# A hybrid decoder step on eight cores: position bias exponentials and attention table loads issued one stage earlier, four of them from another queue

**Trace summary.** How to read it: one execution, slowest core, us unless ns; L and a number is a source line. 1 busy time by engine, 2 the same in 40 slices (tenths; PEclk the granted TensorE clock), 3 DMA queues, 4 the chain that set the end, 5 groups by cost and what they waited for, 6 DMA issues and landing times.

```text
span 2645.5 us, 41881 instructions; the slowest of 8 cores (2626.7 to 2645.5 us)
## 1 busy us (share of the span) xinstructions
PE 2058.2 (78%) x12831; PEld 1097.4 (41%) x12969; DVE 1625.5 (61%) x2813; ACT 1355.0 (51%) x2709; POOL 534.3 (20%) x933
## 2 busy tenths in 40 slices
PE   6858649999688998895845289996878457799985
PEld 3323224444453444342313044445536246644454
DVE  3856938493447867475873876858455144295954
ACT  2454548474355757445544176756543222385843
POOL 3410102130001322010000022313001056431421
PEclk9868879999789999997977589998988655599997
DMA  8999983999932556483464256666587999766866
GB/s 248 212 137 173 122 137 127 197 204 176 143 120 98 182 170 227 147 204 81 128 137 140 67 173 210 214 205 240 153 191 156 215 303 331 249 213 209 239 205 208
DMA packets 136709, 482.15 MB, mean 182 GB/s; under 512 B 16051, under 2 KB 70621, under 8 KB 103059
## 3 DMA queue, kind: packets, MB, share of 16 engines
q1 hardware_dynamic: 77723, 322.12, 39.0%
q0 software_dynamic: 55744, 151.83, 30.5%
q10 hardware_dynamic: 3024, 5.51, 0.7%
HBM read 493.93 MB, written 156.33 MB: 246 GB/s over the span
## 4 chain that ended last, share of the span: by engine, by line
PE 48%; DVE 18%; DMA 12%; issue 11%; ACT 5%; SPq 4%; DVEq 1%; POOL 0%; ACTq 0%; POOLq 0%; another core or an unknown queue 0%
PE ps L1208 18%; PE ps L1886 11%; DMA wslot<-wsc 4%; DVE ffn_P_c0t L2036 4%; PE ps L1243 3%; PE ps L1494 2%; DVE ffn_P_act L2045 2%; DVE yT_P L1163 2%; DMA tile<-xp 2%; PE ps L1072 1%; DVE hT L1127 1%; PE ps L2247 1%; DMA y_p<-tile 1%; PE ps L2412 1%; PE ps L1389 1%
## 5 line engine op out<-in xcount | busy, mean ns | idle before, releaser
L1208 PE MATMUL ps<-hT,wslot 128*128 128x512 bf16 (+1 forms) x4680 | 911.7, 354 | 134.8 <-DMA wslot<-wsc 69.9
L1208 PEld LDWEIGHTS ps<-hT,wslot 128*128 128x128 bf16 x4760 | 438.7, 101 | 595.7 <-issue 162.2
L1997 ACT ACTIVATE ffn_P_c0t<-ps,ffnp 128x512 f32<-128x512 f32 x352 | 277.4, 788 | 78.6 <-DVE ffn_P_act L2045 78.5
L1886 PE MATMUL ps<-ffn_P_act,wslot 128*128 128x512 bf16 x1378 | 315.9, 383 | 2.2 <-issue 0.5
L2039 DVE SCALAR_TENSOR_TENSOR ffn_P_c0t<-ffn_P_up,ffnp,ffn_P_c0t 128x512 f32<-128x512 f32 x352 | 264.4, 751 | 37.3 <-DVE ffn_P_c0t L2036 0.9
L2036 DVE SCALAR_TENSOR_TENSOR ffn_P_c0t<-ffn_P_up,ffnp,ffn_P_c0t 128x512 f32<-128x512 f32 x352 | 262.3, 745 | 27.7 <-ACT ffn_P_c0t L1997 27.3
L1163 DVE TENSOR_TENSOR yT_P<-yT_P,rstd_post 128x512 f32<-128x512 f32 x128 | 86.4, 686 | 297.9 <-ACT rstd_post L1113 297.9
L1673 DVE SCALAR_TENSOR_TENSOR ev_P_cc<-ev_P_ub,cbp,ev_P_cc 128x512 f32<-128x512 f32 x360 | 252.7, 760 | 0.6
L1994 ACT COPY ffn_P_up<-ps 128x512 f32<-128x512 f32 x352 | 206.8, 587 | 40.1 <-PE ps L1208 39.7
L1886 PEld LDWEIGHTS ps<-ffn_P_act,wslot 128*128 128x128 bf16 x1408 | 138.6, 99 | 169.5 <-issue 8.7
L471 POOL DMA_DIRECT2D s_kv<-c x176 | 85.8, 488 | 515.1 <-PE ps L1448 221.6
(11 more groups left out here) (342 smaller groups left out, 2882.6 us busy)
## 6 DMA issues: line engine op xcount, KB each, us to landing
wslot<-wsc SPq DMA_DIRECT2D x198, 1024.0 KB, 7.4
s_kv<-c POOLq DMA_DIRECT2D x128, 510.0 KB, 9.5
od_S_cst<-c SPq DMA_DIRECT2D x48, 1024.0 KB, 7.9
wsc<-w_up POOLq DMA_DIRECT2D x20, 1024.0 KB, 67.0
s_kv<-c POOLq DMA_DIRECT2D x32, 504.0 KB, 9.0
wslot<-wsc SPq DMA_DIRECT2D x20, 768.0 KB, 8.4
wslot<-wsc SPq DMA_DIRECT2D x25, 512.0 KB, 5.6
wstage<-w_in_even SPq DMA_DIRECT2D x10, 1024.0 KB, 14.8
```

Of the source, the lines that this page charges most:

```text
L1208: mm = pe.e.matmul(ps[0:M, 0:T], lhsT=w[:, k, col0:col0 + M], rhs=N.hT[:, k, 0:T], start=(k == 0), stop=(k == 7))
L1886: mm = pe.e.matmul(N.down[o][:, 0:T], lhsT=w[:, j - k0, oc * 128:(oc + 1) * 128], rhs=B.act[:, j, :], start=(j == 0), stop=(j == 21))
L1997: act.e.activation(out=cd, in_=psv, func=AF.Identity, bias=N.ffnp[:, ch, prow + 3:prow + 4], scale=N.ffnp[:, ch, prow + 2:prow + 3]).then_inc(
```

**Old kernel.**

- time, median of 3 runs: 2668.02 us (2666.66 to 2787.32)
- profiled execution: time, span of the slowest core: 2647.02 us, 2645.5 us
- spans of the eight cores: 2626.7 to 2645.5 us
- busy share PE, DVE, ACT, POOL: 78%, 61%, 51%, 20%
- chain that ended last: PE, DVE, DMA, issue, ACT, SPq: 48%, 18%, 12%, 11%, 5%, 4%
- q1 (SyncE's DMA queue), q0 (GpSimd's), share of 16 engines: 39.0%, 30.5%

**Reference program.**

```python
for g, (window, dilation) in enumerate(((128, 1), (512, 4), (2048, 16))):
    J = window // dilation + 1
    bias = rel_bias[t5_bucket(dilation * arange(J)), g * 4:(g + 1) * 4]
    s = einsum('bqhd,bqjhd->bqhj', q, k_sel) + bias      # softmax over all three groups
    ...
```

**Modification.** The loads of the bias and of the one-hot matrix, the exponentials, the scratch and the loads of the odd layer's parameters move from the second group's even stage to the first's, with the loads of tables 0 to 7 behind them. The loads of tables 8 to 11 stay in the second group's even stage, but GpSimd issues them. GpSimd clears the scratch's sources before the stages begin.

```diff
-def sp_tables(N, sp):
+def load_tables(N, sp, tis):
     B, lu = N.par, N["st_lu"]
     sp.wait_ge(lu, "d")
-    for ti, t in enumerate(TABLES):
+    for ti in tis:
+        t = TABLES[ti]
         tp, sig = B.tp[ti], N.ld_tp[ti]
...
@@ pool_table_zeros
     pool.e.memset(B.dil[:], 0.0).then_inc(*up("dil"))
+    pool.e.memset(B.tp[11][:], 0.0).then_inc(*up(("tp", 11)))
@@ pool_tables
-    pool.wait_ge(N["st_lu"], "d")
-    pool.e.memset(B.tp[11][:], 0.0).then_inc(*up(("tp", 11)))
     pool.wait_ge(N["ld_late"], "all")
@@ sp_even
-    if (kind, g) == GROUPS[1]:
+    if (kind, g) == GROUPS[0]:
         sp_bias(N, sp)
     sp_load_w(N, sp, WNUM[place, "E4"])
...
     sp_load_w(N, sp, WNUM[place, "EO0"])
     if (kind, g) == GROUPS[0]:
         load_x(N, sp, "P", 1, range(2, 4))
-    if (kind, g) == GROUPS[1]:
         sp_odd_params(N, sp)
-        sp_tables(N, sp)
+        load_tables(N, sp, range(8))
     sp_load_w(N, sp, WNUM[place, "EO1"])
@@ pool_even
     if (kind, g) == GROUPS[1]:
-        pool_table_zeros(N, pool)
+        load_tables(N, pool, range(8, 12))
@@ pe_even, behind the gate matmuls
-    if (kind, g) == GROUPS[1]:
-        pe_bias(N, pe)
@@ pe_even, behind the matmuls of the head norms
+    if (kind, g) == GROUPS[0]:
+        pe_bias(N, pe)
     pe_ahead(N, pe, place)
@@ act_even, behind the gate exponentials
-    if (kind, g) == GROUPS[1]:
-        act_bias(N, act)
@@ act_even, behind the head norms
+    if (kind, g) == GROUPS[0]:
+        act_bias(N, act)
     act_ahead(N, act, place)
@@ pool_program
     pool_first_weights(N, pool, [7])
+    pool_table_zeros(N, pool)
     for kind, g, what, l in STAGES:
```

**After the run.** Change in run time: +0.71%.

The kernel became slightly slower: median 2684.53 us of five runs against 2666.66 us before, ratio 1.0071 with a 95% interval of 1.0054 to 1.0089, about 19 us. The forecast was 2657 us, 11 us faster.

A forecast was written before the change was run, and what follows sets the result against it. The prediction took SyncE's order of issue to bound the kernel where the change acts. Its terms, -29 + 16 + 2 = -11 us, gave 2657 us, 8 in 10 between 2636 and 2680.

The forecast's parts named there:

- SyncE is through with the moved work, and free for the weight blocks, at about 233.5 us: First group's even stage: moved work, 82.1 us on SyncE, starts behind activations issued at 149.4 us, freeing SyncE at about 233.5 us.
- a weight block then lands within about 13 us: Second group's even stage: a 1,024 KB load took 12.8 us; blocks issued at about 234 us land at 247 to 250 us.
- the shift of 16 us: Second group's even stage: the +16 us term of the sum, for a start later by 14 to 18 us that is kept.
- the v projections set the shift, 14 to 18 us: Second group's even stage: v projections at 232.56 us, not the gate, decide; their weight block lands late, shifting it 14 to 18 us.
- TensorE's old wait in the feed-forward stage falls to 0 to 5 us and gives 27 to 32 us: First feed-forward stage after the second group's even stage: the next weight block leaves at about 341 us; the 31.6 us wait shrinks.
- the moved matmuls and exponentials cost 2 us: Three bias matmuls and seven exponentials change stage: a microsecond or two, mostly hidden under an activation load; +2 us in the sum.
- it ends slower, at about 2695 us, if the scratch and tables hold SyncE for 120 us instead of 82: Slower case: scratch and tables issued while casts keep all 16 DMA engines busy; the second group starts 38 us later still.

**Why the prediction was wrong, step by step.**

**Main cause.** The kernel is 0.7% slower because the eight table loads that the change moved into the first group's even stage, 4,096 pieces of 512 bytes, now stand ahead of the second group's weight blocks in SyncE's queue. TensorE waits for the first of these blocks, a narrow one of 32 KB, 48.8 us on core 1 (40.6 to 48.8 us on the eight cores, median 42.7), and the second group's even stage ends 44 us later in the median core. In the feed-forward stage behind it TensorE's old wait for a weight block (25.7 to 31.6 us) is gone, which gives back 23 us. With the eight loads alone moved back, both waits are gone and the kernel takes 0.9931 of the time before.

**That SyncE is through with the moved work, and free for the weight blocks, at about 233.5 us: right.** The forecast added the 82.1 us that the moved work had taken to the moment at which it starts now. Measured: 232.03 us.

**That a weight block then lands within about 13 us: wrong, and this is the step that failed.** The forecast took the median landing of weight blocks from the trace, 12.8 us, as a property of the block. It is a property of what stands ahead in the queue. Behind the tables the same kind of block took 40 us. TensorE had needed the first block (the gate block) at 223.5 us; issued at 232.0 us and landing in 12.8 us it would have cost 21 us. The other 27.5 us of the 48.8 are the queue. In the forecast's sum it is the shift of 16 us that was mis-sized; it measured 44. With SyncE held until the last table had landed, the block went out at 265.6 us and landed in 9.6 us, only 3 us later than in the changed kernel (8 us in the median of the eight cores). The other blocks did not leave together with the first at about 234 us either, as was forecast: the four went out between 232.0 and 248.9 us, the first holding SyncE for 9.7 us, where each had taken it 0.32 to 0.35 us before. The warning was to be seen before: the table loads' own landing stood at 39.3 us in the same view of the trace of the kernel before as the 12.8 us:

```profile
tp<-LD SPq DMA_DIRECT2D x4, 256.0 KB, 39.3
```

The Trainium skill ("DMA: Bandwidth & Descriptors", Queues, rings and completion order) says that each DMA engine takes the descriptors of one ring in order and takes turns between the rings of different queues. The traces agree with the first: SyncE's block waits behind SyncE's tables (40 us). They fit the second: once SyncE's tables had landed, the block took 9.6 us, while a copy of 512 KB that GpSimd issued in the same stretch took 105.9 us.

**That the v projections set the shift, 14 to 18 us: wrong for the same reason.** The forecast read 7.6 us of idle time ahead of them as a wait for their own weight block. That reading was right, since core 1 names that block with 6.5 us, and it comes again after the change. But the gate block, which the forecast let land at 247 us, landed at 272 us and came first. The v projections, the next matmuls that need a weight block, began at 284.2 us instead of 234.0, when their own block had landed. A smaller slip: the forecast has the gate run when its block lands, but the gate matmuls came 4.4 us behind the block's first use (276.70 against 272.32 us).

**That TensorE's old wait in the feed-forward stage falls to 0 to 5 us and gives 27 to 32 us: the wait right, the size not.** The wait was 25.7 to 31.6 us on the eight cores and is gone; the gain was 23 us. On core 1 the feed-forward of P0 took 145.1 us from border to border before and 122.3 us after: 22.8 us for a wait of 26.1 us. In its place TensorE has a new wait in this stage, 2.3 us on each of the eight cores. It is for ScalarE, which had itself just waited 2.7 us for VectorE; the rows after the change, on core 1:

```profile
494.02 0.63 ACT L2003 ACTIVATE ffn_P_c0t<-ffn_P_c0t 128x512 f32<-128x512 f32 x1 [2.70 <-DVE ffn_P_c0t L2038]
495.32 4.09 PE L1072 MATMUL ps<-hT,ones_bf 128*128 128x512 bf16 x8 [2.28 <-ACT hT L1098]
```

So VectorE seems to have used the old wait to catch up. That is read from these rows, no run isolates it; and it covers 2.3 of the 3.3 to 5.0 us by which the gain of the stage falls short of the wait on the eight cores. The rest is open.

**That the moved matmuls and exponentials cost 2 us: about 1 us at most.** With the eight loads back and all else left as changed, the even stages of the first and the second group end 0.6 and 0.4 us later than before in the median of four cores.

**That it ends slower, at about 2695 us, if the scratch and tables hold SyncE for 120 us instead of 82: not what happened.** SyncE was held for 78.7 us (153.34 to 232.03). The time came near that scenario's side by another way: the delay sat in the queue behind SyncE, where SyncE's own timeline does not show it.

The sum with the measured terms: +44 for the shift and -23 for the wait make +21 us; timed: +19 us (ratio 1.0071). The forecast had +16, -29 and +2.

**What to carry to other kernels.**

When loads in many small pieces move, charge whatever comes behind them in the same queue twice: once for the issue time (36 us here for eight loads), and once for their drain (27 us more). The landing time of a transfer is read from rows in which the same things stand ahead of it, not from the median of its kind. The place for such loads is where the next transfer of that queue cannot start anyway for want of a free slot; here that was the stretch between 259 and 345 us, and moving only the preparation ahead of it, with the last four tables given to GpSimd, was worth 0.7% (no run separates these two). A wait that is removed can pay less than its length: here 23 us for one of 27.9 us, each the median of eight cores.

**What the runs showed of the hardware.**

- SyncE's issue time did not go by the transfer alone: it grew while many small pieces were still ahead. Eight loads of 256 KB took it 35.7 us in pieces of 512 bytes and 5.3 us in pieces of 2 KB of another array. Of the eight, all alike in size, the first took 0.39 us and the last five 4.0 to 8.8 us each; the weight block of 32 KB behind them took 9.7 us, against 0.32 us before. The Trainium skill ("DMA: Bandwidth & Descriptors", Issuing engines are not separate DMA queues) says that the issue time is usually small beside the transfer; here four of the loads held the sequencer for 24.8 us and landed in 39.1 us.
- The four small-piece loads of table 11 held SyncE for 18.59 us before and GpSimd for 3.01 us after (first fence: SyncE before, on core 6; second: GpSimd after). The two are not like for like, as SyncE's stood behind the eight large table loads. And behind the casts GpSimd's table loads needed 112 to 160 us to land, which hurt nobody, since they are used at the end of the second group's feed-forward stage.

```profile
354.58 18.59 SPq L638 DMA_DIRECT2D tp<-LD  x4
```

```profile
199.18 3.01 POOL L639 DMA_DIRECT2D tp<-LD  x4
```

- Behind such a backlog a transfer of 32 KB had no advantage over one of 1,024 KB: 40.0 and 39.7 us.
